# Token tiles of a mixing layer turned by DMA transposes in place of TensorE transposes, with eight accumulating PSUM banks

### What does this kernel compute?

```python
h = rms_norm(x, pre_g[l])                      # x: (32, 2048, 1024) float32
p = jnp.einsum('bsd,de->bse', h, w_in[l])      # 1024 -> 2560
u_a, v_a, g_a, z_b, g_b = jnp.split(p, [D_A, 2 * D_A, 3 * D_A, 3 * D_A + D_B], axis=-1)
a = spatial_gating(gelu(u_a), gelu(v_a), ...) * silu(g_a)   # 128x128 mixing per chunk and head
b = fourier_mix(z_b, w_f[l], b_f[l]) * silu(g_b)            # DFT over 2048 positions and 128 channels
y = jnp.einsum('bse,ed->bsd', jnp.concatenate([a, b], axis=-1), w_out[l])
x = x + rms_norm(y, post_g[l])
```

### What does the change do?

Each scaled bf16 tile in xb is turned into hT by one DMA transpose that SyncE issues, in the place of eight TensorE transposes and a ScalarE copy. The identity and the pT tiles are gone, the PSUM ring has eight banks for six, and xb has four buffers for two. The transpose of a tile stands in SyncE's program right behind the load that its `s1a` issues. hT's readers wait for the transposes of all four tiles.

```diff
-        xb = [sb(f"xb{i}", [128, D], BF16) for i in range(2)]
+        xb = [sb(f"xb{i}", [128, D], BF16) for i in range(4)]
-        pT = [ps(f"pT{i}", [128, 8, 128], BF16) for i in range(2)]
-        pM = [ps(f"pM{i}", [128, 512], F32) for i in range(6)]
+        pM = [ps(f"pM{i}", [128, 512], F32) for i in range(8)]
...
-        def s1b(n):
-            q, e_cv = s1_mid.pop(n)
-            t, tw = pt_ring.acquire()
-            e_tr = None
-            for k in range(8):
-                e_tr = S.emit("pe", lambda h, k=k: h.transpose(out=pT[t][:, k, :], in_=xb[q][:, k * 128:(k + 1) * 128], identity=ident[:]),
-                              waits=[e_cv, tw, e_ident], sem=True if k == 7 else None)
-            xb_ring.release(q, [e_tr])
-            s1_mid[("c", n)] = (t, e_tr)
-
-        def s1c(n):
+        def s1t(n):
             b, i = divmod(n, 16)
             blk, ii = divmod(i, 4)
             gblk = b * 4 + blk
-            hs, hw, _ = ht_cur[gblk]
-            t, e_tr = s1_mid.pop(("c", n))
-            e_ev = S.emit("act", lambda h: h.activation(out=hT[hs][:, :, ii * 128:(ii + 1) * 128], in_=pT[t][:, :, :], func=AF.Copy),
-                          waits=[e_tr, hw], sem=True)
-            pt_ring.release(t, [e_ev])
-            ht_cur[gblk][2] = e_ev
+            hs, hw, e_tiles = ht_cur[gblk]
+            q, e_cv = s1_mid.pop(n)
+            e_tr = S.emit("sp", lambda h: h.dma_start_transpose(out=hT[hs][:, :, ii * 128:(ii + 1) * 128], in_=xb[q][:]),
+                          waits=[e_cv, hw], sem=f"dtr{hs}{ii}", amt=16)
+            xb_ring.release(q, [e_tr])
+            e_tiles.append(e_tr)
...
-        sched = {0: [("a", 0)], 2: [("a", 1)], 6: [("b", 0)], 8: [("a", 2)], 9: [("b", 1)], 10: [("c", 0)], 11: [("a", 3)],
-                 13: [("c", 1)], 14: [("b", 2)], 17: [("b", 3)], 18: [("c", 2)], 21: [("c", 3)]}
-        STG = {"a": s1a, "b": s1b, "c": s1c}
+        sched = {0: [("a", 0), ("t", 0)], 2: [("a", 1), ("t", 1)], 8: [("a", 2), ("t", 2)], 11: [("a", 3), ("t", 3)]}
+        STG = {"a": s1a, "t": s1t}
```

More of the change, by code:

```diff
@@ L107, in build_program @@
     csc_h = din("csc", [128, 384])
-    ident_h = din("ident", [128, 128], BF16)
     da_h = din("da", [128, 4 * 4 * 2 * NJP], BF16)
@@ L127, in build_program @@
         postg = sb("postg", [128, D], F32)
-        ident = sb("ident", [128, 128], BF16)
         cols = sb("cols", [128, 32], F32)
@@ L154, in build_program @@
         c_mh = cols[:, 22:23]
-        pm_ring = Ring(6)
-        pt_ring = Ring(2)
+        pm_ring = Ring(8)
         ht_ring = Ring(2)
@@ L161, in build_program @@
         ot_ring = Ring(4)
-        xb_ring = Ring(2)
+        xb_ring = Ring(4)
         gv_ring = Ring(2)
@@ L183, in build_program @@
         e_pconst = [e_c1, e_c2, e_c3, e_stz]
-        e_ident = dma_load(ident[:], ident_h[:, :])
         late = {}
@@ L307, in s1a @@
                 hs, hw = ht_ring.acquire()
-                ht_cur[gblk] = [hs, hw, None]
+                ht_cur[gblk] = [hs, hw, []]
             q, qw = xb_ring.acquire()
@@ L632, in build_program @@
         win_group(1536, 512, "z")
-        for st_, n_ in (("a", 0), ("a", 1), ("b", 0), ("a", 2), ("b", 1), ("c", 0), ("a", 3), ("b", 2), ("c", 1), ("b", 3), ("c", 2), ("c", 3)):
-            {"a": s1a, "b": s1b, "c": s1c}[st_](n_)
+        for st_, n_ in (("a", 0), ("t", 0), ("a", 1), ("t", 1), ("a", 2), ("t", 2), ("a", 3), ("t", 3)):
+            {"a": s1a, "t": s1t}[st_](n_)
         win_group(512, 512, "v")
@@ L652, in build_program @@
                 t0 = s2_tasks(0, 0)
-                sch1 = {0: [("a", 4)], 1: [("a", 5)], 2: [("b", 4)], 3: [("a", 6), ("b", 5)], 4: [("c", 4)],
-                        5: [("a", 7), ("b", 6)], 6: [("c", 5)], 7: [("b", 7), ("c", 6), ("c", 7)]}
+                sch1 = {0: [("a", 4), ("t", 4)], 1: [("a", 5), ("t", 5)], 3: [("a", 6), ("t", 6)], 5: [("a", 7), ("t", 7)]}
                 for ti in range(8):
@@ L662, in build_program @@
                 merged = t0[8:] + t1[8:]
-                sch2 = {12: [("a", 8)], 14: [("a", 9)], 17: [("b", 8)], 18: [("a", 10)], 19: [("b", 9)], 20: [("c", 8)],
-                        21: [("a", 11)], 23: [("c", 9)], 24: [("b", 10)], 27: [("b", 11)], 28: [("c", 10)], 31: [("c", 11)]}
+                sch2 = {12: [("a", 8), ("t", 8)], 14: [("a", 9), ("t", 9)], 18: [("a", 10), ("t", 10)], 21: [("a", 11), ("t", 11)]}
                 for mi, t in enumerate(merged):
@@ L754, in host_constants @@
     csc = np.concatenate([np.cos(angc), np.sin(angc), np.ones((128, 128))], axis=1).astype(np.float32)
-    ident = np.eye(128, dtype=np.float32).astype(ml_dtypes.bfloat16)
     return (np.ascontiguousarray(da.reshape(128, -1).astype(np.float32).astype(ml_dtypes.bfloat16)),
-            np.ascontiguousarray(csc), ident)
+            np.ascontiguousarray(csc))
 def make_in_maps(x, pre_g, post_g, w_in, ln_g, ln_b, w_s, b_s, w_f, b_f, w_out, n_cores, nb):
     f = np.float32
-    da, csc, ident = host_constants()
+    da, csc = host_constants()
     shared = {
@@ L774, in make_in_maps @@
         "csc": csc,
-        "ident": ident,
         "da": da,
```

### What does the profiler show before the change?

How to read it: one execution, slowest core, us unless ns; L and a number is a source line. 1 busy time by engine, 2 the same in 40 slices (tenths; PEclk the granted TensorE clock), 3 DMA queues, 4 the chain that set the end, 5 groups by cost and what they waited for, 6 DMA issues and landing times.

```text
span 1053.1 us, 14066 instructions; the slowest of 8 cores (1044.9 to 1053.1 us)
## 1 busy us (share of the span) xinstructions
PE 958.1 (91%) x5394; PEld 510.6 (48%) x5394; DVE 495.9 (47%) x813; ACT 465.1 (44%) x877; POOL 272.2 (26%) x584
## 2 busy tenths in 40 slices
PE   2359969989999999999999999998999999998994
PEld 1124434448444544447544444457544445447642
DVE  2342322438575334337675325227676334227674
ACT  3233546641335556461235656552234655541231
POOL 1011212320343232220243222230243323210143
PEclk8669989999999999999999999999999999999998
DMA  6950344210685212110586121210387120000386
GB/s 198 266 176 19 101 144 136 81 40 1 221 294 177 68 40 64 58 41 1 170 285 225 60 62 42 63 56 2 141 296 244 40 80 21 1 1 1 106 302 232
DMA packets 36211, 119.92 MB, mean 114 GB/s; under 512 B 4656, under 2 KB 4784, under 8 KB 36016
## 3 DMA queue, kind: packets, MB, share of 16 engines
q1 hardware_dynamic: 26928, 85.46, 26.5%
q0 software_dynamic: 9216, 33.56, 8.0%
HBM read 85.45 MB, written 33.55 MB: 113 GB/s over the span
## 4 chain that ended last, share of the span: by engine, by line
PE 83%; DMA 7%; DVE 4%; ACT 3%; issue 1%; SPq 1%; POOL 1%; DVEq 0%; ACTq 0%
PE p_pM L357 81%; DMA s_guT<-w_in 3%; PE p_pT L335 2%; DMA s_xbuf<-w_out 2%; DMA s_sgbT<-w_in 1%; ACT s_hT L346 1%; DVE p_pM L455 1%; DVE s_guT L457 1%; SPq L171 1%; ACT s_sga L429 1%; DMA s_vnG<-x 1%; DVE s_xb L320 1%; ACT s_xb L313 0%; DMA s_xbuf<-x 0%; DMA out<-s_vnG 0%
## 5 line engine op out<-in xcount | busy, mean ns | idle before, releaser
L357 PE MATMUL p_pM<-s_hT,s_wi 128*128 128x512 bf16 x1536 | 341.0, 379 | 0.0
L357 PE MATMUL p_pM<-s_wi,s_hT 128*128 128x512 bf16 x1024 | 234.4, 388 | 15.1 <-ACT s_hT L346 15.1
L357 PEld LDWEIGHTS p_pM<-s_hT,s_wi 128*128 128x128 bf16 x1536 | 148.5, 98 | 171.0
L357 PEld LDWEIGHTS p_pM<-s_wi,s_hT 128*128 128x128 bf16 x1024 | 107.7, 107 | 129.9 <-ACT s_hT L346 17.5
L592 ACT ACTIVATE s_gv<-p_pM 128x512 f32<-128x512 f32 x128 | 75.2, 593 | 178.6 <-PE p_pM L357 178.6
L455 DVE SCALAR_TENSOR_TENSOR p_pM<-p_pM,s_cols,s_cst 128x512 f32<-128x512 f32 x64 | 48.2, 753 | 193.8 <-PE p_pM L357 193.8
L357 PE MATMUL p_pM<-s_wo,s_guT 128*128 128x512 bf16 x512 | 121.0, 379 | 0.0
L357 PE MATMUL p_pM<-s_wo,s_sgbT 128*128 128x512 bf16 x512 | 120.9, 379 | 0.0
L596 DVE TENSOR_TENSOR s_z_sb<-p_pM,s_postg 128x512 f32<-128x512 f32 x128 | 82.4, 686 | 76.2 <-ACT s_gv L592 76.2
L431 POOL TENSOR_TENSOR s_guT<-s_guT,s_sga 128x512 bf16<-128x512 bf16 x64 | 73.6, 1152 | 162.5 <-ACT s_sga L429 162.5
L320 DVE TENSOR_SCALAR s_xb<-s_xbuf,s_stt 128x1024 bf16<-128x1024 f32 x64 | 48.0, 753 | 102.0 <-POOL s_stt L318 95.8
(11 more groups left out here) (50 smaller groups left out, 830.5 us busy)
## 6 DMA issues: line engine op xcount, KB each, us to landing
s_xbuf<-x SPq DMA_DIRECT2D x64, 512.0 KB, 3.9
s_vnG<-x SPq DMA_DIRECT2D x64, 512.0 KB, 5.4
out<-s_vnG POOLq DMA_DIRECT2D x64, 512.0 KB, 5.3
s_sgbT<-w_in SPq DMA_DIRECT2D x24, 256.0 KB, 5.7
s_guT<-w_in SPq DMA_DIRECT2D x16, 256.0 KB, 5.3
s_xbuf<-w_out SPq DMA_DIRECT2D x8, 512.0 KB, 4.4
s_DA<-da SPq DMA_DIRECT2D x1, 2064.0 KB, 14.7
s_postg<-postg_bc SPq DMA_DIRECT2D x1, 512.0 KB, 15.5
```

Of the source, the lines that this page charges most:

```text
L357: e = S.emit("pe", lambda h, oap=oap, lhsT=lhsT, rhs=rhs, st=st, sp_=sp_: h.matmul(oap, lhsT=lhsT, rhs=rhs, start=st, stop=sp_), waits=(li ...
```

### How long did it take before?

| | |
|---|---|
| time, median of 3 (lowest to highest) | 1055.53 us (1054.89 to 1057.53) |
| profiled execution, span of its slowest core | 1053.1 us |
| TensorE matmul busy | 958.1 us, 91% |
| VectorE busy | 495.9 us, 47% |
| ScalarE busy | 465.1 us, 44% |
| GpSimd busy | 272.2 us, 26% |
| share of the chain that ended last: TensorE, DMA, VectorE, ScalarE | 83%, 7%, 4%, 3% |
| of it the transposes into pT, and the copies to hT | 2%, 1% |
| transposes into pT: 512, busy | 41.2 us |
| copies pT to hT on ScalarE: 64, busy | 65.0 us |
| queue of SyncE's loads: share of the 16 DMA engines | 26.5% |

### What happened to the run time?

Run time went down by 4.1%.

The changed kernel took 1014.87 us (median of four runs; 1056.53 us for the kernel before in the same runs), a ratio of 0.959 with a 95% interval of 0.9565 to 0.9615. One of the four (1189.65 us, with four cores at a clock near 0.80), one run with TensorE's transposes put back and two with every transpose doubled were disturbed: ratios and differences go by the other runs alone, whose median is 1013.8 us for the changed kernel and, beside four of the five experiments, 1056.1 us for the kernel before. The forecast was 1016 us.

What follows compares the result with a forecast made beforehand. The prediction took TensorE to set the pace in steady state, a block of 512 tokens taking 38.2 us. Gains of 27 + 10 + 4 = 41 us led to a forecast of 1016 us, range 1000 to 1090.

Steps and rivals of the forecast that it cites:

- the right main part: TensorE in steady state: eight transposes fewer per tile, 0.45 us on the chain, for tiles 4 to 63: 27 us gained.
- The copy on ScalarE: Block ends: TensorE's 15.1 us wait for ScalarE's copy, 3.9 once, twelve others about 0.8 each: about 10 us gained.
- Two more PSUM banks: Fourier parts: two more groups start before gate evictions end; of 13.4 us waited there, 4 us gained.
- The start: The 34.8 us in which transposes wait for VectorE's tiles count as nothing, since the next block needs the same late tiles.
- The transfers stay hidden: Load queue: one more 256 KB transfer per tile, nearest row landing in 5.7 us, stays hidden in a 38.2 us block.
- The strongest: Slower side: a turned tile in small pieces takes 7 us of the queue, 43.6 us a block, about 1130 us.
- the transposes in series: Slower side: eight DMA transposes of 1309 ns, 10.5 us a tile, 42 us a block, about 1110 us; chance 0.15.

### Why was the prediction right?

The forecast of 1016 us was met by 1014.87 us (1013.8 in the median from which the differences are taken), and by the right main part; the two smaller parts came out somewhat larger than forecast and the start a little worse. The three terms, 27 + 10 + 4 = 41 us, taken from 1055.5 give 1014.5; why 1016 was put in its place is not said. The main cause of the gain: TensorE, which sets the pace, no longer spends 0.45 us per tile of 128 tokens on eight transposes. With the transposes of 52 of the 64 tiles put back on TensorE, unread, and six banks, the kernel took 1043.5 us, against 1020.3 us with six banks alone: 23.2 us, close to 52 x 0.45 = 23.4. For 60 tiles that makes the 27 us of the forecast (an estimate; the other eight tiles were not tried).

- **The copy on ScalarE, forecast at 10 us.** Right in kind, and for the reason given. (The row gives 15.1 - 3.9 = 11.2 us for the twelve waits, 0.9 each and not 0.8.) With the copies of the same 52 tiles put back and the next block waiting for them, the kernel took 1030.9 us, 10.6 us more than with six banks alone. With the same copies and no wait for them it took 1019.7 us, no more than without them. It was the place of the last copy at the block's end that cost time, not ScalarE's 60 us of work. Each of these waits cost about 1.0 us: between the ends of the first and the second sequence's projections, with three of them, the copies alone cost 3.0 us.
- **Two more PSUM banks, forecast at 4 us.** Right in kind, too small. With six banks in place of eight the changed kernel took 1020.3 us, 6.5 us more. The forecast took its 4 us from TensorE's wait for the gate evictions, and that wait went from 10.0 back to its old 13.4 us, 3.4 us of it; but a Fourier part as a whole, up to the output projection, took 34.0 us in place of 32.1, and there are four.
- **The start, forecast at no gain.** Right in effect, with a small loss. In the kernel before TensorE stood for 34.8 us at transposes of tiles that VectorE had not yet scaled; in the kernel after it stood for 51.5 us (53.4 - 1.9) at tiles not yet turned. TensorE's timeline from 20 to 90 us shows it, first before, then after (start us, us, instruction, in brackets the idle time before it and its releaser):

```profile
32.34 7.92 PE L357 MATMUL p_pM<-s_wi,s_hT 128*128 128x512 bf16 x24 [1.12 <-ACT s_hT L346]
63.41 1.04 PE L335 MATMUL p_pT<-s_ident,s_xb 128*128 128x128 bf16 x8 [23.15 <-DVE s_xb L320]
...
79.15 11.04 PE L357 MATMUL p_pM<-s_wi,s_hT 128*128 128x512 bf16 x44 [1.12 <-ACT s_hT L346]
```

```profile
39.62 15.28 PE L342 MATMUL p_pM<-s_wi,s_hT 128*128 128x512 bf16 x64 [23.92 <-DMA s_hT<-s_xb]
82.44 7.84 PE L342 MATMUL p_pM<-s_wi,s_hT 128*128 128x512 bf16 x26 [27.55 <-DMA s_hT<-s_xb]
```

  After the change TensorE does all 64 matmuls of its first tasks by 55 us, since no transpose bars its way, and then waits for the second block's tiles all the same. That block starts at 82.44 us, 3.3 us later than before. The 6.9 us that these two cores are apart by the end of the first sequence's projections come from the blocks behind that point (between the medians of all eight cores it is only 3.0 us).
- **The transfers stay hidden.** Right. A turned tile landed in 5.2 us, against 5.7 us for the row that the forecast leaned on, a plain load of the same 256 KB. Each block has four tiles and lasts 35.4 us. With the transposes of 52 tiles issued twice the kernel took 1012.0 us, no more than with single ones: there is room for a second set.
- **The ways to the slower side.** The strongest was that a turned tile in small pieces takes 7 us of the queue, a price for which no row stood; it was put at 1130 us, beyond the range's end of 1090. Neither this nor the transposes in series came. A turned tile does move in small pieces: packets under 512 bytes rose from 4656 to 72096, about 1050 per tile. But it took about 1.8 us of the 16 DMA engines' time (39.0% of 1012.2 us less 26.5% of 1053.1 us, over 64), and about 1.3 us by the second set of 52 (45.8% of 1010.3 us less the 39.0% of 1012.2), not 7. The Trainium skill, "VectorE: DVE Perf Modes", the three transpose paths, gives 1309 ns for a 128x128 transpose by DMA; by that, as an estimate, eight in series take 10.5 us, and the trace does not agree, since eight in one instruction landed in 5.2 us, 0.65 us each. The Trainium skill, "Advanced Engine Details and Errata", X-Bar Transpose (TRN2), says that a transpose by DMA is as fast as a plain one; by time to landing the trace agrees (5.2 us against 5.6 us for a 256 KB load in the same trace), by the engines' time it does not, as the last section shows.

Between the ends of the first and the second sequence's projections, on cores where the granted clock stayed at 1.00 (2.4 GHz), the parts leave no rest: that period lasts 228.1 us in the changed kernel, 230.1 with six banks, 237.2 with the 16 tiles' transposes on TensorE besides, and 240.1 in the kernel before. Of these 12.0 us the banks make 2.0, the transposes 7.1, and the last 2.9 are what the awaited copies cost alone (3.0). Nothing is left in it for the two more xb buffers of the change. Counted up for the whole kernel, as an estimate, four Fourier parts make 8 us, 60 tiles 27 and twelve waits 12, together 47; measured were 42.3 us (1056.1 - 1013.8). The start, where the second block begins 3.3 us later, accounts for a part of the difference; the rest is not traced. So the forecast's 41 us came this near partly by luck: it had the banks and the waits too small, and the loss at the start at nothing.

### What carries over to other kernels?

Where one engine works without a pause, every piece of helper work on it costs its full time, and a piece moved to an idle engine or queue is worth count times duration, read from the chain; the busy time taken from an engine that nobody waits for was worth nothing here, and only its last result before a wait counted. Check that the new path's time per piece, to landing and not only its share of the queue, fits into the time between the piece's making and its use. At the start, where no work is there to hide it, a longer path shows.

### What did the runs show of the hardware that was not expected?

- SyncE was held 1.24 us by the issue of one DMA transpose of a 128x1024 bf16 tile (median of 64; 0.33 us for the 512 KB load beside it), and up to 8.45 us in the start, where the queue held other transfers. The second of two transposes in a row held it 2.17 us in the median.
- Per byte a transpose took the DMA engines about one and a half times to twice as long as the kernel's plain loads: 115.7 us of the 16 engines' time for the 16.76 MB that the queue moved more, 6.9 us per MB, against 279.1 us for 85.46 MB before, 3.3 us per MB. The loads themselves may have got slower beside the transposes (4.6 us to landing for an x tile, from 3.9), and the second set of 52 transposes took 67.9 us for 13.64 MB, 5.0 us per MB. The time to landing does not show this.
- The granted clock fell behind short waits of TensorE in some Fourier parts and not in others of the same kernel. After the same last wait of 1.86 us for VectorE it was 0.50 (1.2 GHz) from 684 to 687 us in the third Fourier part of core 2 of the changed kernel, and 1.00 (2.4 GHz) from 456 to 459 us in its second; the two periods differ by 1.5 us.
